# The order of VectorE's adds and low parts in the steps of the MLP's second layer

## The chip, the cores and the metric

One core of a Trainium2 chip runs the whole step. The metric is device time in microseconds (us), the median of the timed runs. The core's engines have their own instruction streams and meet only through semaphores: TensorE (PE in rows, its weight loads PEld), VectorE (DVE), ScalarE (ACT), GpSimd (POOL), and SyncE (SP), which issues most transfers.

## The reference

The kernel is one decoder step: latent attention and gated linear attention side by side, an output projection, and a squared-ReLU MLP between two layer norms, for 1024 prompt tokens and 8 new ones. All of it is float32. The change touches the end, `h @ w2` and its sum with the residual:

```python
def post_block(x, mix, ln1_g, ln1_b, w1, w2, ln2_g, ln2_b):
    x = layer_norm(ALPHA * x + mix, ln1_g, ln1_b)
    h = jnp.square(jax.nn.relu(x @ w1)) @ w2
    return layer_norm(ALPHA * x + h, ln2_g, ln2_b)
```

## The kernel before

Activations lie transposed: 128 partitions of features, 1032 tokens along a row (T), halves of 516 (TH), blocks of 258 (BW). A float32 product is made of three matmuls: each operand is split into a high part, rounded by ScalarE, and a low part, the rest, subtracted by VectorE; high·high, low·high and high·low are summed in PSUM.

The second layer uses Strassen's scheme in Winograd's form: seven products, P1 to P7, in place of eight, over combinations of the hidden blocks and of quadrants of w2 that were stored before. The hidden dimension (16 pairs of tiles, the last two left for the layer after) is cut into four groups of 2, 4, 4 and 4 pairs. That gives 28 steps, x = 0 to 27, product by product within a group (`ORDER` P1, P6, P7, P5, P4, P2, P3). Steps 0 to 6 are small (operands of 1032 and 1024 columns), steps 7 to 27 large (2064 and 2048). Step 7 is the first large one.

Step x goes through these hands:

- SyncE loads its two raw operands (L2698, L2701) into one of two staging buffers, w2 first, hidden block second. It may do so once both low parts of step x-2 are made (L2692).
- ScalarE makes the high parts (L2712, L2713), when the load has landed and TensorE has finished step x-3.
- VectorE makes the low parts, `dve_prep_h` (L2719) and `dve_prep_w` (L2725), when the high part is there. Both count on `pb_lo`.
- TensorE (`pe_steps`, L2750) waits for both, then makes four products d = 0 to 3, one PSUM slot each. Slot d must have been emptied by step x-1 (`step_free`, L2664).
- VectorE adds each product to a running sum in SBUF (L2799 in group 0, where it also scales the residual; L2801 later), and that frees the slot. In steps 0 to 2 ScalarE copies instead (L2766).

VectorE's stream is written out by hand in `dve_steps`: at step x first the low parts of step x+2, then the four adds of step x. In the last seven steps whole accumulators are joined too (`joined`, L2776, 2064 columns); the seventh join, P4 + P7, stands before the adds of step 25. At step 26 the low parts of four blocks of the remaining hidden tiles (`hid_split_lo`, L2861) stand before the adds, at step 27 those of the remaining w2 rows (`w2c_split_lo`, L2871).

GpSimd sums the accumulators' columns (`pool_y_sums`, L2902): three adds after join 6, three after step 25's last add, four after step 26's and four after step 27's. After step 27 TensorE takes the first two of these sums for a mean (L2924), and then runs the last layer (L2952), which starts once step 27's third slot is free.

Of the kernel before, what the change touches and what calls it, by code (L numbers as in the profile page):

```python
# [13 lines left out]
ALU = mybir.AluOpType  # L14
ACT = mybir.ActivationFunctionType
AX = mybir.AxisListType
F32 = mybir.dt.float32
# [19 lines left out]
ALPHA = 2.0 ** 0.25  # L37
# [38 lines left out]
def hymba_step(nc, a, out, scratch, zs, hvs, w2s):  # L76

    with ExitStack() as ctx:
        def sem(name):
            return ctx.enter_context(nc.semaphore(name))  # L80

        def sb(at, name, shape, dt=F32):

            assert at % 8 == 0, name
            with nc.sbuf_tensor(name + "_below", [P, at], F32):
                with nc.sbuf_tensor(name, shape, dt) as t:
                    return t
# [62 lines left out]
        def plink(pool, ins):  # L150

            steps["pool"] += 1
            ins.then_inc(pool_step, 1)
            pool.wait_ge(pool_step, steps["pool"])
# [98 lines left out]
        ds = Banks("score_bank", [6], [("xm", b) for b in range(3)] + [("u", u) for u in range(NU)])  # L253
# [1588 lines left out]
        zs_stored, zb_loaded, w1early_loaded, ONE_IN = x_loaded[3], x_loaded[4], x_loaded[5], 16  # L1842
# [439 lines left out]
        def slot(s):  # L2282
            return psum[:, 2 * s:2 * s + 2, 0:BW]

        def two(t):
            return t.rearrange("p (s c) -> p s c", s=2)
# [342 lines left out]
        STEPS = [(g, p) for g in range(len(GROUPS)) for p in ORDER]  # L2629
        NS = len(STEPS)  # L2630
        LAST7 = NS - 7
# [15 lines left out]
        def staging(x):  # L2647
            if x < 7:
                i = 1 + (x - 1) % 2 if x else 0
                return stw0[i], sth0[i]  # L2650
            return stw[x % 2], sth[x % 2]

        def var_of(x):
            return (1, 0, 2)[x % 3]
# [3 lines left out]
        pb_hi, pb_lo, y_mm, PB = mwa_hi, mwa_lo, pa_mm, NPROD  # L2658
        acc_done, y_copied, y_added = (sem(n) for n in ("y_sums_done", "y_copied", "y_added"))

        def step_copied(x):
            return x < 3

        def step_free(eng, x, d):  # L2664

            copies = sum(step_copied(e) for e in range(x))
            if step_copied(x):
                eng.wait_ge(y_copied, 4 * copies + d + 1)
            else:
                eng.wait_ge(y_added, 4 * (x - copies) + d + 1)  # L2670


        def group_of(x):
            return GROUPS[STEPS[x][0]]

        def acc_of(p):
            return acc[:, 4 * ACC_OF[p]:4 * ACC_OF[p] + 4, :]
# [37 lines left out]
        def dve_prep_h(dve, x):  # L2715

            G, r, (ws, hs) = group_of(x)[1], var_of(x), staging(x)
            dve.wait_ge(pb_hi, PB + 2 * x + 1)
            dve.tensor_tensor(vhl[r][:, 0:TH * G], hs[:, 0:TH * G], vhh[r][:, 0:TH * G].bitcast(F32), ALU.subtract).then_inc(pb_lo, 1)  # L2719

        def dve_prep_w(dve, x):

            G, r, (ws, hs) = group_of(x)[1], var_of(x), staging(x)
            dve.wait_ge(pb_hi, PB + 2 * x + 2)
            dve.tensor_tensor(vwl[r][:, 0:512 * G], ws[:, 0:512 * G], vwh[r][:, 0:512 * G].bitcast(F32), ALU.subtract).then_inc(pb_lo, 1)  # L2725
# [42 lines left out]
        def dve_steps(dve):  # L2768
            A = {p: acc_of(p) for p in ORDER}
            Z_OF = {"P5": 1, "P3": 2, "P4": 3, "P2": 4}  # L2770

            def joined(p, q, n):

                if n:
                    dve.wait_ge(acc_done, n)
                dve.tensor_tensor(A[p], A[p], A[q], ALU.add).then_inc(acc_done, 1)  # L2776

            for x in range(NS):
                g, p = STEPS[x]
                if 3 <= x + 2 < NS:  # L2780
                    dve_prep_h(dve, x + 2)
                    dve_prep_w(dve, x + 2)
                if x == LAST7 + 4:
                    joined("P4", "P7", 5)
                if x == NS - 2:
                    hid_split_lo(dve)
                if x == NS - 1:
                    w2c_split_lo(dve)
                for d in range(4):
                    if step_copied(x):  # L2790
                        break
                    y = two(acc_of(p)[:, d, :])
                    if d == 0 and g == 0:
                        dve.wait_ge(zb_loaded, ONE_IN + 16 * Z_OF[p])
                    if d == 0 and x == LAST7 + 4:
                        dve.wait_ge(acc_done, 7)
                    dve.wait_ge(y_mm, PB + 4 * x + d + 1)
                    if g == 0:
                        dve.scalar_tensor_tensor(y, y, -ALPHA if p == "P3" else ALPHA, slot(d), ALU.mult, ALU.add).then_inc(y_added, 1)  # L2799
                    else:  # L2800
                        dve.tensor_tensor(y, y, slot(d), ALU.add).then_inc(y_added, 1)  # L2801
                if LAST7 <= x < LAST7 + 4:
                    step_free(dve, x, 3)
                if x == LAST7:
                    joined("P2", "P1", 0)
                if x == LAST7 + 1:
                    joined("P1", "P6", 1)
                if x == LAST7 + 2:
                    joined("P7", "P1", 2)
                    joined("P3", "P1", 0)  # L2810
                if x == LAST7 + 3:
                    joined("P3", "P5", 4)
                    joined("P5", "P7", 5)


        NC = 4
# [3 lines left out]
        hch, hcl = (sb(VR_AT[0] + i * NC * T, f"last_hid_{n}", [P, NC, T], F32R) for i, n in enumerate(("hi", "lo")))  # L2820
# [6 lines left out]
        HC_BASE, WC_BASE = PB + 2 * NS, PB + 2 * NS + NC  # L2827
# [16 lines left out]
        def hid_tile(k):  # L2844
            return hv[:, 2 * k:2 * k + 2, :]
# [9 lines left out]
                ins = act.activation(wcjunk[:, k, :, :], w2c_tile(w2c, k), ACT.Copy, scale=-1.0 / D, accum_out=wmean[:, k:k + 1])  # L2855
            alink(act, ins)

        def hid_split_lo(dve):
            for k in range(NC):
                dve.wait_ge(pb_hi, HC_BASE + k + 1)  # L2860
                dve.tensor_tensor(two(hcl[:, k, :]), hid_tile(k), two(hch[:, k, :]).bitcast(F32), ALU.subtract).then_inc(pb_lo, 1)  # L2861

        def w2c_split_hi(act):
            act.wait_ge(y_mm, PB + 4 * (NS - 1))
# [3 lines left out]
        def w2c_split_lo(dve):  # L2868
            for k in range(NC):
                dve.wait_ge(pb_hi, WC_BASE + k + 1)  # L2870
                dve.scalar_tensor_tensor(w2c_tile(wcl, k), w2c_tile(w2c, k), wmean[:, k:k + 1], w2c_tile(wch, k).bitcast(F32), ALU.add, ALU.subtract).then_inc(pb_lo, 1)  # L2871
# [24 lines left out]
        def pool_y_sums(pool):  # L2896
            def part(h, ms, first):
                s = ysum[:, h * TH:(h + 1) * TH]
                for i, m in enumerate(ms):
                    if first and i == 0:  # L2900
                        continue
                    ins = pool.tensor_tensor(s, acc[:, KD * h + ms[0], :] if first and i == 1 else s, acc[:, KD * h + m, :], ALU.add)  # L2902
                    if first or i < len(ms) - 1:
                        plink(pool, ins)
                return ins

            pool.wait_ge(acc_done, 6)
            part(1, range(4, 8), True)
            step_free(pool, NS - 3, 3)
            part(0, range(4, 8), True)  # L2910
            step_free(pool, NS - 2, 3)
            part(0, range(4), False).then_inc(ysum_done, 1)
            step_free(pool, NS - 1, 3)
            part(1, range(4), False).then_inc(ysum_done, 1)
# [142 lines left out]
        PE = [pe_project, pe_gla, pe_mla_in, pe_mla, pe_out, pe_hidden, pe_steps, pe_last]  # L3057
        AC = [act_project, act_gla, act_mla_in, act_mla, act_out, act_hidden, act_steps, act_last]
        DV_ = [dve_gla_early, dve_project, dve_gla, dve_mla_in, dve_mla, dve_out, dve_hidden, dve_steps, dve_last]

        block = ctx.enter_context(nc.Block())
# [21 lines left out]
        @block.gpsimd  # L3083
        def _(pool):
            pool_project(pool)
            pool_gla(pool)
            pool_out(pool)
            pool_y_sums(pool)
            pool_last(pool)
# [93 lines left out]
```

## Time and profile before

| what | value |
|---|---|
| timed runs, median (lowest, highest) | 1357.07 us (1356.28, 1357.45) |
| span of the profiled execution | 1357.1 us |
| TensorE busy | 1272.0 us, 94% |
| VectorE busy | 846.9 us, 62% |
| ScalarE busy | 564.7 us, 42% |
| GpSimd busy | 172.4 us, 13% |
| mean granted TensorE clock | 0.968 of full speed |

The profiled execution has no time of its own beside its span; the span of 1357.1 us is the median of the timed runs within rounding, so nothing is added around it. An engine's "idle before" in a row is time in which it waited, and the name after the arrow is what ended that wait. Clock 1.00 is 2.4 GHz, 0.50 is 1.2 GHz.

### The profile page before, as it was taken

How to read it: one execution, taken by the hardware profiler on the slowest of the kernel's cores; microseconds unless marked ns; L12 is line 12 of the kernel's file. 1: busy time of each engine (PE TensorE's matmuls, PEld its weight loads, DVE VectorE, ACT ScalarE, POOL GpSimd, SP SyncE). 2: the span in 40 equal slices, each digit the busy share in tenths (PEclk: the TensorE clock that was granted, in tenths of full speed). 3: DMA queues.
4: the chain of work that ended last, by engine and by line, in shares of the span. 5: the costliest groups of instructions: out<-in, count | busy, mean ns of one | idle time of the engine just before them, and what ended most of it. 6: DMA issues, size and time to landing. Idle time of an engine off the chain costs nothing. (4 is left out here: it accounts for less than half of the span.)

```text
span 1357.1 us, 24773 instructions
## 1 busy us (share of the span) xinstructions
PE 1272.0 (94%) x9778; PEld 1188.9 (88%) x9778; DVE 846.9 (62%) x1356; ACT 564.7 (42%) x933; POOL 172.4 (13%) x216
## 2 busy tenths in 40 slices
PE   7999998999988997899999799999998999999896
PEld 7987787888767776799999799999998999999896
DVE  4212222345597776576797777777757666668978
ACT  3212323133645445635654445445464333333425
POOL 3424333010000000023100000000000000000653
PEclk9999998999889998999999899999999999999998
DMA  7748888333312002153226676766698655554103
GB/s 287 229 138 287 280 272 283 109 94 94 104 39 51 10 1 94 32 168 99 79 87 237 218 282 235 267 238 235 244 311 307 212 187 188 184 181 145 53 9 118
DMA packets 110713, 226.92 MB, mean 167 GB/s; under 512 B 12756, under 2 KB 60134, under 8 KB 106503
## 3 DMA queue, kind: packets, MB, share of 16 engines
q1 hardware_dynamic: 104454, 208.56, 44.8%
q0 software_dynamic: 6144, 16.79, 4.0%
q8 instruction: 77, 1.26, 0.4%
q14 instruction: 38, 0.30, 0.1%
HBM read 165.54 MB, written 58.73 MB: 165 GB/s over the span
## 5 line engine op out<-in xcount | busy, mean ns | idle before, releaser
L2750 PE MATMUL psum<-step_hid_hi,step_w_hi 128*128 128x258 f32 x784 | 159.2, 284 | 7.9 <-DVE y_sums L2799 3.8
L355 PE MATMUL psum<-xTh,win_hi 128*128 128x344 f32 (+1 forms) x432 | 149.7, 347 | 9.6 <-DVE xTl L408 9.6
L2750 PE MATMUL psum<-step_hid_hi,step_w_lo 128*128 128x258 f32 x784 | 158.5, 284 | 0.0
L2750 PE MATMUL psum<-step_hid_lo,step_w_hi 128*128 128x258 f32 x784 | 157.8, 283 | 0.0
L355 PE MATMUL psum<-xTl,win_hi 128*128 128x344 f32 (+1 forms) x432 | 141.3, 327 | 0.0
L355 PE MATMUL psum<-xTh,win_lo 128*128 128x344 f32 (+1 forms) x432 | 141.1, 327 | 0.0
L2750 PEld LDWEIGHTS psum<-step_hid_hi,step_w_hi 128*128 128x128 f32 x784 | 122.7, 191 | 8.8 <-DVE step_w_lo L2725 4.1
L2750 PEld LDWEIGHTS psum<-step_hid_hi,step_w_lo 128*128 128x128 f32 x784 | 122.0, 190 | 0.0
L2750 PEld LDWEIGHTS psum<-step_hid_lo,step_w_hi 128*128 128x128 f32 x784 | 121.5, 190 | 0.0
L2401 PE MATMUL psum<-x_t_hi,w_variant_hi 128*128 128x258 f32 x512 | 104.9, 287 | 11.8 <-DVE product_sums L2495 10.9
L355 PEld LDWEIGHTS psum<-xTh,win_hi 128*128 128x128 f32 (+1 forms) x432 | 83.2, 193 | 24.8 <-issue 24.3
L2401 PE MATMUL psum<-x_t_lo,w_variant_hi 128*128 128x258 f32 x512 | 104.8, 287 | 0.0
L2401 PE MATMUL psum<-x_t_hi,w_variant_lo 128*128 128x258 f32 x512 | 104.2, 285 | 0.0
L2712 ACT ACTIVATE step_hid_hi<-step_hid_raw 128x2064 fp32r<-128x2064 f32 x21 | 40.6, 1933 | 151.9 <-PE psum L2750 140.1
L1924 PE MATMUL psum<-mix_hi,wout_split 128*128 128x258 f32 x512 | 93.9, 284 | 1.2 <-DVE mix_lo L2074 1.2
L2401 PEld LDWEIGHTS psum<-x_t_hi,w_variant_hi 128*128 128x128 f32 x512 | 80.6, 192 | 12.7 <-issue 12.7
L2801 DVE TENSOR_TENSOR y_sums<-y_sums,psum 128x516 f32<-128x516 f32 x84 | 55.5, 687 | 52.5 <-PE psum L2750 52.5
L270 POOL DMA_DIRECT2D v_pages<-in_pages x128 | 68.8, 538 | 118.8 <-issue 112.8
L355 PEld LDWEIGHTS psum<-xTl,win_hi 128*128 128x128 f32 (+1 forms) x432 | 83.1, 192 | 0.4
L355 PEld LDWEIGHTS psum<-xTh,win_lo 128*128 128x128 f32 (+1 forms) x432 | 83.1, 192 | 0.2
L2902 POOL TENSOR_TENSOR y_column_sums<-y_sums 128x516 f32<-128x516 f32 x2 | 5.4, 2724 | 597.4 <-DVE y_sums L2776 595.9
L1924 PEld LDWEIGHTS psum<-mix_hi,wout_split 128*128 128x128 f32 x512 | 79.6, 189 | 1.5 <-DVE mix_lo L2074 1.4
(406 smaller groups left out, 3026.7 us busy)
## 6 DMA issues: line engine op xcount, KB each, us to landing
hid_rows<-hid_variants SPq DMA_DIRECT2D x14, 1806.0 KB, 6.9
step_hid_raw<-hid_rows SPq DMA_DIRECT2D x21, 1032.0 KB, 7.6
k_pages<-in_pages SPq DMA_DIRECT2D x128, 160.0 KB, 3.1
v_pages<-in_pages POOLq DMA_DIRECT2D x128, 128.0 KB, 4.3
w_raw<-in_w SPq DMA_DIRECT2D x16, 1024.0 KB, 5.2
step_w_raw<-w_sums SPq DMA_DIRECT2D x12, 1024.0 KB, 5.1
step_w_raw<-in_w SPq DMA_DIRECT2D x9, 1024.0 KB, 5.3
win_raw<-in_w_in SPq DMA_DIRECT2D x17, 512.0 KB, 6.9
```

The costliest lines, as they stand in the source:

```text
L270: eng.dma_start(dst[:, u % 2, j, :], src).then_inc(done[u % 2], 16)
L355: mm = pe.matmul(psum[0:M, 3 * (m % 2) + b, 0:BLK], w[:, m % 2, k, 0:M], x[:, k, b * BLK:(b + 1) * BLK], start=(k == 0 and i == 0), stop=( ...
L1924: mm = pe.matmul(out_bank(KD * b + m), wohl[:, i, part, w], mx[:, k, :], start=(i == 0 and n == 0), stop=(i == KD - 1 and n == 2))
L2401: mm = pe.matmul(o[:, s, :], w[:, k * P:(k + 1) * P], x[:, k, xv_cols(s)], start=(not more and k == 0 and i == 0), stop=(k == 3 and i == 2 ...
L2712: act.activation(vhh[r][:, 0:TH * G], hs[:, 0:TH * G], ACT.Copy).then_inc(pb_hi, 1)
L2750: mm = pe.matmul(slot(d)[:, s, :], wt[r][:, w], ht[r][:, TH * f + s * BW:TH * f + (s + 1) * BW], start=(f == 0 and i == 0), stop=(f == G - ...
L2801: dve.tensor_tensor(y, y, slot(d), ALU.add).then_inc(y_added, 1)
L2902: ins = pool.tensor_tensor(s, acc[:, KD * h + ms[0], :] if first and i == 1 else s, acc[:, KD * h + m, :], ALU.add)
```

## The change

VectorE's adds are put into a function of their own (`add_y`), and the order is written per step:

- step 5: adds 0 and 1, low hidden part of step 7, adds 2 and 3, low w2 part of step 7;
- step 6: all four adds, then both low parts of step 8;
- step 25: adds 0 and 1, low hidden part of step 27, adds 2 and 3, low w2 part, then the join P4 + P7;
- step 26: one block of the last hidden tiles' low parts, one add, and so on in turn;
- all other steps as before.

GpSimd's second group of sums waits for that join in place of step 25's last add. No instruction is added or taken away.

```diff
@@ -2775,30 +2775,52 @@
                     dve.wait_ge(acc_done, n)
                 dve.tensor_tensor(A[p], A[p], A[q], ALU.add).then_inc(acc_done, 1)
 
+            def add_y(x, d):
+                g, p = STEPS[x]
+                if step_copied(x):
+                    return
+                y = two(acc_of(p)[:, d, :])
+                if d == 0 and g == 0:
+                    dve.wait_ge(zb_loaded, ONE_IN + 16 * Z_OF[p])
+                dve.wait_ge(y_mm, PB + 4 * x + d + 1)
+                if g == 0:
+                    dve.scalar_tensor_tensor(y, y, -ALPHA if p == "P3" else ALPHA, slot(d), ALU.mult, ALU.add).then_inc(y_added, 1)
+                else:
+                    dve.tensor_tensor(y, y, slot(d), ALU.add).then_inc(y_added, 1)
+
+            def add_ys(x, ds=range(4)):
+                for d in ds:
+                    add_y(x, d)
+
             for x in range(NS):
-                g, p = STEPS[x]
-                if 3 <= x + 2 < NS:
+                if x == 5:
+                    add_ys(x, (0, 1))
+                    dve_prep_h(dve, x + 2)
+                    add_ys(x, (2, 3))
+                    dve_prep_w(dve, x + 2)
+                elif x == 6:
+                    add_ys(x)
                     dve_prep_h(dve, x + 2)
                     dve_prep_w(dve, x + 2)
-                if x == LAST7 + 4:
+                elif x == LAST7 + 4:
+                    add_ys(x, (0, 1))
+                    dve_prep_h(dve, x + 2)
+                    add_ys(x, (2, 3))
+                    dve_prep_w(dve, x + 2)
+                    step_free(dve, x, 3)
                     joined("P4", "P7", 5)
-                if x == NS - 2:
-                    hid_split_lo(dve)
-                if x == NS - 1:
+                elif x == NS - 2:
+                    for d in range(4):
+                        hid_split_lo(dve, d)
+                        add_y(x, d)
+                elif x == NS - 1:
                     w2c_split_lo(dve)
-                for d in range(4):
-                    if step_copied(x):
-                        break
-                    y = two(acc_of(p)[:, d, :])
-                    if d == 0 and g == 0:
-                        dve.wait_ge(zb_loaded, ONE_IN + 16 * Z_OF[p])
-                    if d == 0 and x == LAST7 + 4:
-                        dve.wait_ge(acc_done, 7)
-                    dve.wait_ge(y_mm, PB + 4 * x + d + 1)
-                    if g == 0:
-                        dve.scalar_tensor_tensor(y, y, -ALPHA if p == "P3" else ALPHA, slot(d), ALU.mult, ALU.add).then_inc(y_added, 1)
-                    else:
-                        dve.tensor_tensor(y, y, slot(d), ALU.add).then_inc(y_added, 1)
+                    add_ys(x)
+                else:
+                    if 3 <= x + 2:
+                        dve_prep_h(dve, x + 2)
+                        dve_prep_w(dve, x + 2)
+                    add_ys(x)
                 if LAST7 <= x < LAST7 + 4:
                     step_free(dve, x, 3)
                 if x == LAST7:
@@ -2855,10 +2877,9 @@
                 ins = act.activation(wcjunk[:, k, :, :], w2c_tile(w2c, k), ACT.Copy, scale=-1.0 / D, accum_out=wmean[:, k:k + 1])
             alink(act, ins)
 
-        def hid_split_lo(dve):
-            for k in range(NC):
-                dve.wait_ge(pb_hi, HC_BASE + k + 1)
-                dve.tensor_tensor(two(hcl[:, k, :]), hid_tile(k), two(hch[:, k, :]).bitcast(F32), ALU.subtract).then_inc(pb_lo, 1)
+        def hid_split_lo(dve, k):
+            dve.wait_ge(pb_hi, HC_BASE + k + 1)
+            dve.tensor_tensor(two(hcl[:, k, :]), hid_tile(k), two(hch[:, k, :]).bitcast(F32), ALU.subtract).then_inc(pb_lo, 1)
 
         def w2c_split_hi(act):
             act.wait_ge(y_mm, PB + 4 * (NS - 1))
@@ -2906,7 +2927,7 @@
 
             pool.wait_ge(acc_done, 6)
             part(1, range(4, 8), True)
-            step_free(pool, NS - 3, 3)
+            pool.wait_ge(acc_done, 7)
             part(0, range(4, 8), True)
             step_free(pool, NS - 2, 3)
             part(0, range(4), False).then_inc(ysum_done, 1)
```

On VectorE around steps 4 to 7, before: `step_hid_lo0`/`step_w2_lo0` are the low parts of step 7, `lo2` those of step 8, `lo1` with 1032 columns those of step 6; `y_sums<-y_sums,psum` are adds.

```order
L2799 SCALAR_TENSOR_TENSOR y_sums<-y_sums,psum 128x516 x4
L2719 TENSOR_TENSOR step_hid_lo1<-step_hid_first2,step_hid_hi1 128x1032
L2725 TENSOR_TENSOR step_w2_lo1<-step_w2_first2,step_w2_hi1 128x1024
L2799 SCALAR_TENSOR_TENSOR y_sums<-y_sums,psum 128x516 x4
L2719 TENSOR_TENSOR step_hid_lo0<-step_hid_raw1,step_hid_hi0 128x2064
L2725 TENSOR_TENSOR step_w2_lo0<-step_w2_raw1,step_w2_hi0 128x2048
L2799 SCALAR_TENSOR_TENSOR y_sums<-y_sums,psum 128x516 x4
L2719 TENSOR_TENSOR step_hid_lo2<-step_hid_raw0,step_hid_hi2 128x2064
L2725 TENSOR_TENSOR step_w2_lo2<-step_w2_raw0,step_w2_hi2 128x2048
```

The same place after the change:

```order
L2787 SCALAR_TENSOR_TENSOR y_sums<-y_sums,psum 128x516 x4
L2719 TENSOR_TENSOR step_hid_lo1<-step_hid_first2,step_hid_hi1 128x1032
L2725 TENSOR_TENSOR step_w2_lo1<-step_w2_first2,step_w2_hi1 128x1024
L2787 SCALAR_TENSOR_TENSOR y_sums<-y_sums,psum 128x516 x6
L2719 TENSOR_TENSOR step_hid_lo0<-step_hid_raw1,step_hid_hi0 128x2064
L2787 SCALAR_TENSOR_TENSOR y_sums<-y_sums,psum 128x516 x2
L2725 TENSOR_TENSOR step_w2_lo0<-step_w2_raw1,step_w2_hi0 128x2048
L2787 SCALAR_TENSOR_TENSOR y_sums<-y_sums,psum 128x516 x4
L2719 TENSOR_TENSOR step_hid_lo2<-step_hid_raw0,step_hid_hi2 128x2064
L2725 TENSOR_TENSOR step_w2_lo2<-step_w2_raw0,step_w2_hi2 128x2048
L2719 TENSOR_TENSOR step_hid_lo1<-step_hid_raw1,step_hid_hi1 128x2064
```

The adds of step 5 (two of the x6, and the x2) have moved ahead of step 7's low w2 part, and those of step 6 (x4) ahead of both low parts of step 8; the order from step 7 on is as it was.

On VectorE from the joins after step 24 on, before: `step_hid_lo1` is step 27's low part, `last_hid_lo` that of the last layer's hidden tiles, `y_sums<-y_sums` a join.

```order
L2776 TENSOR_TENSOR y_sums<-y_sums 128x2064 x2
L2719 TENSOR_TENSOR step_hid_lo1<-step_hid_raw1,step_hid_hi1 128x2064
L2725 TENSOR_TENSOR step_w2_lo1<-step_w2_raw1,step_w2_hi1 128x2048
L2776 TENSOR_TENSOR y_sums<-y_sums 128x2064
L2801 TENSOR_TENSOR y_sums<-y_sums,psum 128x516 x4
L2861 TENSOR_TENSOR last_hid_lo<-hid_variants,last_hid_hi 128x1032 x4
L2801 TENSOR_TENSOR y_sums<-y_sums,psum 128x516 x4
L2871 SCALAR_TENSOR_TENSOR last_w2_lo<-last_w2_raw,w2_row_means,last_w2_hi 128x2x512 x4
L2801 TENSOR_TENSOR y_sums<-y_sums,psum 128x516 x4
```

The same place after the change:

```order
L2776 TENSOR_TENSOR y_sums<-y_sums 128x2064 x2
L2789 TENSOR_TENSOR y_sums<-y_sums,psum 128x516 x2
L2719 TENSOR_TENSOR step_hid_lo1<-step_hid_raw1,step_hid_hi1 128x2064
L2789 TENSOR_TENSOR y_sums<-y_sums,psum 128x516 x2
L2725 TENSOR_TENSOR step_w2_lo1<-step_w2_raw1,step_w2_hi1 128x2048
L2776 TENSOR_TENSOR y_sums<-y_sums 128x2064
L2882 TENSOR_TENSOR last_hid_lo<-hid_variants,last_hid_hi 128x1032
L2789 TENSOR_TENSOR y_sums<-y_sums,psum 128x516
L2882 TENSOR_TENSOR last_hid_lo<-hid_variants,last_hid_hi 128x1032
L2789 TENSOR_TENSOR y_sums<-y_sums,psum 128x516
```

The adds of step 25 stand around step 27's low hidden part, its low w2 part and the seventh join follow them, and the adds of step 26 stand singly between the last hidden blocks.

## Rows read from the trace of the kernel before

**Rows 1.** Page, busy time, share of the span, instructions of TensorE.

```profile
PE 1272.0 (94%) x9778; PEld 1188.9 (88%) x9778; DVE 846.9 (62%) x1356; ACT 564.7 (42%) x933; POOL 172.4 (13%) x216
```

**Rows 2.** Timeline, TensorE: start, length, work, idle before and its releaser.

```profile
1040.32 0.48 PE L2750 MATMUL psum<-step_hid_hi,step_w_hi 128*128 128x258 f32 x2 [2.93 <-DVE y_sums L2799]
...
1047.14 0.48 PE L2750 MATMUL psum<-step_hid_hi,step_w_hi 128*128 128x258 f32 x2 [0.83 <-DVE y_sums L2799]
...
1269.80 0.48 PE L2750 MATMUL psum<-step_hid_hi,step_w_hi 128*128 128x258 f32 x2 [3.58 <-DVE y_sums L2801]
...
1294.45 1.03 PE L2924 MATMUL psum<-y_column_sums,consts 128*128 128x258 f32 x4
...
1295.13 0.47 PE L2952 MATMUL psum<-last_hid_hi,last_w_hi 128*128 128x258 f32 x1
```

**Rows 3.** Timeline, VectorE, steps 4 to 7.

```profile
1031.65 0.69 DVE L2799 SCALAR_TENSOR_TENSOR y_sums<-y_sums,psum 128x516 f32<-128x516 f32 x1 [0.24 <-PE psum L2750]
...
1035.06 2.31 DVE L2719 TENSOR_TENSOR step_hid_lo<-step_hid_raw,step_hid_hi 128x2064 fp32r<-128x2064 f32 x1 [2.72 <-ACT step_hid_hi L2712]
...
1039.48 2.49 DVE L2799 SCALAR_TENSOR_TENSOR y_sums<-y_sums,psum 128x516 f32<-128x516 f32 x4
...
1053.76 1.29 DVE L2801 TENSOR_TENSOR y_sums<-y_sums,psum 128x516 f32<-128x516 f32 x2
```

**Rows 4.** Timeline, ScalarE: high parts of steps 9, 10, last layer.

```profile
1047.37 1.94 ACT L2712 ACTIVATE step_hid_hi<-step_hid_raw 128x2064 fp32r<-128x2064 f32 x1 [5.18 <-DMA step_hid_raw<-hid_rows]
...
1058.99 1.93 ACT L2712 ACTIVATE step_hid_hi<-step_hid_raw 128x2064 fp32r<-128x2064 f32 x1 [7.88 <-PE psum L2750]
...
1266.31 3.93 ACT L2851 ACTIVATE last_hid_hi<-hid_variants 128x1032 fp32r<-128x1032 f32 x4 [7.80 <-PE psum L2750]
...
1283.21 4.28 ACT L2866 ACTIVATE last_w_hi<-last_w_raw,w_row_means 128x1024 fp32r<-128x1024 f32 x4 [8.81 <-PE psum L2750]
```

**Rows 5.** DMA issues, hidden blocks of steps 9 and 10: KB, us to landing.

```profile
step_hid_raw<-hid_rows SPq DMA_DIRECT2D x1, 1032.0 KB, 7.3
...
step_hid_raw<-hid_rows SPq DMA_DIRECT2D x1, 1032.0 KB, 8.8
```

**Rows 6.** Timeline, VectorE, steps 25 to 27.

```profile
1260.00 2.30 DVE L2719 TENSOR_TENSOR step_hid_lo<-step_hid_raw,step_hid_hi 128x2064 fp32r<-128x2064 f32 x1
...
1262.22 3.39 DVE L2725 TENSOR_TENSOR step_w_lo<-step_w_raw,step_w_hi 128x2048 fp32r<-128x2048 f32 x1
...
1265.53 3.39 DVE L2776 TENSOR_TENSOR y_sums<-y_sums 128x2064 f32<-128x2064 f32 x1
...
1268.96 2.50 DVE L2801 TENSOR_TENSOR y_sums<-y_sums,psum 128x516 f32<-128x516 f32 x4
...
1271.37 7.98 DVE L2861 TENSOR_TENSOR last_hid_lo<-hid_variants,last_hid_hi 128x1032 fp32r<-128x1032 f32 x4
...
1283.15 0.69 DVE L2801 TENSOR_TENSOR y_sums<-y_sums,psum 128x516 f32<-128x516 f32 x1 [2.00 <-PE psum L2750]
...
1284.40 8.73 DVE L2871 SCALAR_TENSOR_TENSOR last_w_lo<-last_w_raw,w_row_means,last_w_hi 128x1024 fp32r<-128x1024 f32 x4 [0.55 <-ACT last_w_hi L2866]
...
1293.06 2.48 DVE L2801 TENSOR_TENSOR y_sums<-y_sums,psum 128x516 f32<-128x516 f32 x4
```

**Rows 7.** Timeline, GpSimd: column sums.

```profile
1260.17 3.29 POOL L2902 TENSOR_TENSOR y_column_sums<-y_sums 128x516 f32<-128x516 f32 x1 [595.88 <-DVE y_sums L2776]
...
1283.99 8.06 POOL L2902 TENSOR_TENSOR y_column_sums<-y_column_sums,y_sums 128x516 f32<-128x516 f32 x4 [5.73 <-DVE y_sums L2801]
...
1295.62 5.43 POOL L2902 TENSOR_TENSOR y_column_sums<-y_column_sums,y_sums 128x516 f32<-128x516 f32 x4 [3.57 <-DVE y_sums L2801]
```

**Rows 8.** Windows, TensorE: busy, granted clock, DMA share.

```profile
360.00:380.00 20.00, 18.02 (x87) 0.50 0.48 139
...
1040.30:1047.00 6.70, 6.00 (x48) 1.00 0.90 317
...
1271.10:1274.50 3.40, 3.40 (x18) 0.50 0.00 0
```

## The prediction

> **What bounds the kernel now.** I read the page's busy shares first. TensorE is busy for 1272.0 of 1357.1 us and every other engine for far less [rows 1], so time can come only from stretches in which TensorE waits or is slow. Then the timeline of TensorE through the second layer. Three rows there show idle time and name what ended it: 2.93 us before step 6, 0.83 before step 7, 3.58 before step 26, all released by an add of VectorE [rows 2]. From step 8 to step 25 the engine doesn't stop: ScalarE is released by the end of step 7 at 1058.99 and by the end of step 25 at 1266.31 [rows 4], which is 207.32 us for 18 steps, 11.52 each. Step 26 ends at 1283.21 [rows 4], so it took 16.90, or 5.38 too much. 3.58 of that is the idle time; the other 1.80 is the clock, 0.50 (1.2 GHz) from 1271.1 to 1274.5 [rows 8], soon after the gap.
>
> The cause is to be seen on VectorE. Step 5's first product was ready long before its add at 1039.48, but both low parts of step 7 stood in front, and the first of them waited 2.72 us for ScalarE [rows 3]. At step 25 two low parts and the join stood in front of the adds, from 1260.00 to 1268.96 [rows 6].
>
> **The first large steps.** A small step is half a large one, 5.76, so its four products come 1.44 apart. Step 4's last product released VectorE at 1031.65 [rows 3], so step 5's come at about 1033.1, 1034.5, 1036.0 and 1037.4 (estimates). An add takes 0.62 (2.49 for four), a large low part 2.2 [rows 3]. In the new order: adds 0 and 1 are done by 1035.2; the low hidden part, whose high part was there at 1035.06 [rows 3], by 1037.4; adds 2 and 3 by 1038.7; the low w2 part by 1040.9. TensorE needs step 5's first add at 1037.4: the 2.93 goes. Step 7 needs its low w2 part (1040.9) and step 6's first add (1041.5) at 1043.2, when step 6 ends: the 0.83 goes. Step 7 starts at 1047.14 - 3.76 = 1043.4 and ends at 1054.9.
>
> What is late next: the low w2 part of step 7 ends at 1040.9 in place of 1039.5, 1.4 later, since it now stands behind four adds, two of which wait for TensorE. Behind it SyncE waits with step 9's load, and that load is a chain of its own: ScalarE waited 5.18 us for it and began at 1047.37 [rows 4], VectorE's low parts of step 9 came behind, and behind those the adds of step 7, which the change leaves there. Their first began at 1053.76 [rows 3]; now 1055.2, done 1055.8. Step 8 needs it, so TensorE, free at 1054.9, idles about 1 us and starts step 8 at 1055.9. Before, it started at 1047.14 + 11.52 = 1058.7. **Gain 2.8**, not 3.8.
>
> The load that no row shows is step 9's at its new time. It landed in 7.3 us, step 10's in 8.8 [rows 5]. I take 7.3, since it is the same transfer at the same place in the queue, behind the same others. With 8.8 the gain is 1.3; with a load early enough to leave no gap it is 3.8. Step 10's own load is issued later too: step 8's low parts now follow step 6's last add (about 1043.9) and end near 1048.4. But ScalarE waited 7.88 us for TensorE, not for that load, before it could start on step 10 [rows 4]; 8.8 after issue it lands at 1057.6, and step 9 starts only at 1067.4. From there each step has the spare it had, and I cost the shift at nothing.
>
> **The last steps.** Step 25's products are ready at 1257.8, 1260.7, 1263.5 and 1266.3, counting back from 1266.31 by 2.88. VectorE, free at 1260.0, does adds 0 and 1 (1261.3), the low hidden part (1263.6), add 2 (1264.2), then waits 2.1 us for add 3 (1266.9), a new wait; behind it stand the low w2 part (1269.1), the join (1271.3), and behind those ScalarE's row sums of w2 (1.1 us spare), GpSimd's second sums, and the hidden blocks. TensorE finds add 0 done 5 us early: the 3.58 goes and, with no gap, the 1.80 of low clock. Step 26 ends at 1277.8, step 27 at 1289.1, if nothing else is late.
>
> So the question is whether VectorE can follow to the hand-over, where the last layer (first matmul 1295.13 before [rows 2]) needs the w2 low parts, step 27's third add and GpSimd's sum. Here GpSimd slows VectorE: the low w2 part of step 27 took 3.39 beside its sums [rows 6], where a part of that size took 2.31 without [rows 3]; four blocks took 7.98 and four w2 rows 8.73 [rows 6], and GpSimd's own four sums 8.06 beside these against 5.43 beside work out of PSUM [rows 7]. That reads as taking turns, about 1.1 us each. Adds read PSUM and kept their 0.62. With turns: join done 1271.3; in each of four rounds a block takes 1.15, then its add 0.62 runs while GpSimd has its 1.1, so a round is 2.3 but for the last, and the fourth add is done at 1280.0. GpSimd's first three sums, one before, one behind the low hidden part and one in VectorE's new wait, end at about 1266.1, before the low w2 part, which is therefore not held. The four w2 rows, held in turn, run from 1280.0 to 1288.0 (ScalarE has each high part before), adds 0 to 2 to 1289.8, GpSimd's fourth sum to 1289.1. TensorE, there at 1289.1, takes the means for 0.7 us as before and starts the last layer at about 1289.9. **Gain 5.2.** The cover is thin, 0.2 us; each us that VectorE is later costs one.
>
> The Trainium skill, SBUF — State Buffer, section "Who interferes with whom", says that a VectorE instruction with two SBUF inputs contends with GpSimd's reads for the whole instruction, and one with at most one such input does not. By that rule the adds between the blocks hide GpSimd's turns, and the sum stays; held in full on every block, as if the adds hid nothing, it would be that of the first rival.
>
> Sum: 2.8 + 5.2 = 8.0. Against the profiled span of 1357.1, which equals the median of the timed runs, that gives 1349.1. The rest of the last layer keeps its places from its first matmul on.
>
> **The rivals.**
> *VectorE bounds the hand-over.* The blocks took 7.98 for four with the first one free, so a held one takes (7.98 - 1.15) / 3 = 2.28. If the adds hide nothing, four rounds of 2.28 + 0.62 end at 1282.9, the rows at 1291.6, the third add at 1293.5: the last layer starts 1.6 early, total 4.4, 1352.7. TensorE would then idle 4.4 us, more than the 3.58 after which its clock fell; with 1.80 for that, 1354.5. For it: the thin cover. Against it: the adds at their own 0.62, and the 5.43.
> *The load takes the place of the wait.* At 8.8 us for step 9 the first part is worth 1.3: 1350.6. For it: step 9's chain was already the one VectorE waited on. Against: 7.3 was measured in that very place.
> *Slower: the clock falls and stays low.* The place is the new idle time before step 8. Between 360 and 380 us TensorE was at 0.50 for the whole stretch although busy for 18.02 of 20 [rows 8]. A low stretch costs half its length; a 20 us one, 10 us, gives 1359.1, and from 16 us on the change loses. Against it: after the longer gap of 2.93 the clock was 1.00 through step 6 [rows 8], and after 3.58 it fell for 3.4 us only. The Trainium skill, TensorE: Matmul & The Clock Gate, section "HAM oscillation — how this bites in real kernels", warns that idle gaps between matmul groups re-throttle the engine; the trace agrees for the gap before step 26, not for that before step 6.
> *Nothing happens.* The adds move but TensorE finds another wait of the same length at both places: 1357.1. Against it: at both places the low parts for the coming step lie long done, and only the add's slot was awaited.
>
> **How the numbers follow.** Forecast 0.56 (1347.9 to 1350.2: all 3.8 of the first part, to 1 us lost at the hand-over), the load 0.16, the hand-over 0.2, nothing 0.04, slower 0.04. About 0.2%, 2.7 us, is what a measurement of this kernel can tell from no change, so faster means below 1354.4: forecast, load and nearly all of the hand-over, 0.90; same 0.07; slower 0.03. The range goes from 1347.5 to 1353.0, which takes in the hand-over without its clock and leaves out its far end.
>
> **What would show it.** On TensorE no idle row before steps 6, 7 and 26, one of about 1 us before step 8 released by an add; ScalarE's ends of steps 25 and 26 11.5 apart, and clock 1.00 between; the last layer's first matmul about 8.0 earlier, with less than 0.5 us idle before it. VectorE: step 7's low w2 part done 1.4 later, blocks of about 1.7 with their hold, and a wait of about 2 us before step 25's fourth add. It is wrong if step 9's load lands past 8.8, if TensorE idles over 2 us at the hand-over, or if the clock is at 0.50 in a stretch that had 1.00.

## The result and the profile after

Seven runs of each kernel, and two more comparisons in the course of the experiments:

| kernel | median, us (runs) | ratio to the kernel before, 95% interval |
|---|---|---|
| before, with the first result | 1356.95 (7) | |
| changed, first result | 1349.37 (7) | 0.9929 [0.9907, 0.9952] |
| changed, second comparison | 1349.76 (10) | 0.9946 [0.9925, 0.9967] |
| changed, third comparison | 1348.32 (6) | 0.9935 [0.9909, 0.9960] |

The change makes the kernel faster: none of the three intervals reaches 1. Over all runs on record, the mean of 50 runs of the kernel before is 1357.3 us (standard error 0.4) and that of 23 runs of the changed one 1348.9 (0.7): 8.4 less, with 0.8 of error. The forecast was 8.0 less.

The profiled execution spans 1350.4 us and was timed at 1352.55. In the runs that list both, the time is 1.6 to 3.7 us longer than the span, 1.9 on average. So "nothing is added around it", as was read from the span and the median before, doesn't hold.

TensorE first, the timeline of the changed kernel, to be laid beside [rows 2]. Three idle rows were there before steps 6, 7 and 26. Now there is one in the large steps, before step 8, and the last two rows are the means and the first matmul of the last layer.

```profile
1055.78 0.36 PE L2750 MATMUL psum<-step_hid_hi,step_w_hi 128*128 128x258 f32 x1 [2.54 <-DVE y_sums L2789]
...
1287.68 1.10 PE L2945 MATMUL psum<-y_column_sums,consts 128*128 128x258 f32 x4
...
1288.44 0.47 PE L2973 MATMUL psum<-last_hid_hi,last_w_hi 128*128 128x258 f32 x1
```

The 2.93, 0.83 and 3.58 are gone, as said. The new gap was forecast at about 1 us and is 2.54. The windows of TensorE in the same trace (length, busy, granted clock, DMA share, GB/s) show what followed it, and that step 26 is without its slow stretch [rows 8]:

```profile
1057.00:1060.40 3.40, 3.40 (x18) 0.50 1.05 398
...
1264.90:1276.40 11.50, 11.50 (x98) 1.00 0.01 1
```

After the new gap the clock stood at 0.50 for 3.4 us; after step 25 it stayed at 1.00.

VectorE around steps 5 to 7, to be laid beside [rows 3]:

```profile
1030.16 0.69 DVE L2787 SCALAR_TENSOR_TENSOR y_sums<-y_sums,psum 128x516 f32<-128x516 f32 x1 [0.33 <-PE psum L2750]
...
1031.68 0.69 DVE L2787 SCALAR_TENSOR_TENSOR y_sums<-y_sums,psum 128x516 f32<-128x516 f32 x1 [0.82 <-PE psum L2750]
...
1033.81 2.31 DVE L2719 TENSOR_TENSOR step_hid_lo<-step_hid_raw,step_hid_hi 128x2064 fp32r<-128x2064 f32 x1
...
1036.04 1.28 DVE L2787 SCALAR_TENSOR_TENSOR y_sums<-y_sums,psum 128x516 f32<-128x516 f32 x2
...
1037.24 2.28 DVE L2725 TENSOR_TENSOR step_w_lo<-step_w_raw,step_w_hi 128x2048 fp32r<-128x2048 f32 x1
...
1039.44 1.88 DVE L2787 SCALAR_TENSOR_TENSOR y_sums<-y_sums,psum 128x516 f32<-128x516 f32 x3
...
1054.94 2.49 DVE L2789 TENSOR_TENSOR y_sums<-y_sums,psum 128x516 f32<-128x516 f32 x4
```

Everything there is 1.5 us earlier than before (step 4's last add began at 1030.16, not 1031.65), because of stretches upstream that the change doesn't touch. With these 1.5 us put back, the rows are the forecast's: add 0 of step 5 at 1033.2 (1033.1), the low w2 part of step 7 done at 1041.0 (1040.9). But step 7's first add begins at 1054.94, or 1056.4 with the 1.5 us put back, where 1055.2 was forecast. ScalarE's rows [rows 4] and the DMA issue [rows 5] tell why:

```profile
1048.55 1.93 ACT L2712 ACTIVATE step_hid_hi<-step_hid_raw 128x2064 fp32r<-128x2064 f32 x1 [7.63 <-DMA step_hid_raw<-hid_rows]
...
1055.00 1.93 ACT L2712 ACTIVATE step_hid_hi<-step_hid_raw 128x2064 fp32r<-128x2064 f32 x1 [2.71 <-DMA step_hid_raw<-hid_rows]
...
1264.94 3.96 ACT L2873 ACTIVATE last_hid_hi<-hid_variants 128x1032 fp32r<-128x1032 f32 x4 [7.80 <-PE psum L2750]
...
1276.45 4.28 ACT L2887 ACTIVATE last_w_hi<-last_w_raw,w_row_means 128x1024 fp32r<-128x1024 f32 x4 [3.39 <-PE psum L2750]
```

```profile
step_hid_raw<-hid_rows SPq DMA_DIRECT2D x1, 1032.0 KB, 8.6
```

Step 9's load took 8.6 us in place of 7.3, ScalarE's start on it came that much later, and all of the chain behind it. The row at 1055.00 shows that step 10's load, too, was now waited for, 2.71 us, but without harm. The last two rows are the ends of steps 25 and 26: 11.51 apart, where they were 16.90 apart.

VectorE in the last steps, to be laid beside [rows 6], and GpSimd's four sums [rows 7]:

```profile
1258.63 1.28 DVE L2789 TENSOR_TENSOR y_sums<-y_sums,psum 128x516 f32<-128x516 f32 x2
...
1264.88 0.69 DVE L2789 TENSOR_TENSOR y_sums<-y_sums,psum 128x516 f32<-128x516 f32 x1 [2.02 <-PE psum L2750]
...
1267.69 2.30 DVE L2776 TENSOR_TENSOR y_sums<-y_sums 128x2064 f32<-128x2064 f32 x1
...
1269.91 1.23 DVE L2882 TENSOR_TENSOR last_hid_lo<-hid_variants,last_hid_hi 128x1032 fp32r<-128x1032 f32 x1
...
1271.05 0.68 DVE L2789 TENSOR_TENSOR y_sums<-y_sums,psum 128x516 f32<-128x516 f32 x1
...
1271.65 1.75 DVE L2882 TENSOR_TENSOR last_hid_lo<-hid_variants,last_hid_hi 128x1032 fp32r<-128x1032 f32 x1
...
1278.44 7.99 DVE L2892 SCALAR_TENSOR_TENSOR last_w_lo<-last_w_raw,w_row_means,last_w_hi 128x1024 fp32r<-128x1024 f32 x4
...
1286.35 2.48 DVE L2789 TENSOR_TENSOR y_sums<-y_sums,psum 128x516 f32<-128x516 f32 x4
```

```profile
1278.66 8.94 POOL L2923 TENSOR_TENSOR y_column_sums<-y_column_sums,y_sums 128x516 f32<-128x516 f32 x4 [1.84 <-DVE y_sums L2789]
```

The wait for step 25's fourth product is 2.02 (2.1 forecast), the join runs in 2.30, not 3.39, a block takes 1.23 when free and 1.75 when GpSimd's turn is partly behind an add (1.7 forecast), the w2 rows 7.99, and TensorE passes from its last product to the means and the last layer without a gap.

Two stretches split the span so that what happens upstream drops out. The first goes from step 4's last add on VectorE to ScalarE's release by the end of step 25: 1266.31 - 1031.65 = 234.66 before, 1264.94 - 1030.16 = 234.78 after. The second goes from there to the last layer's first matmul: 28.82 before, 23.50 after. So in this execution the last steps gave 5.3, the first large steps nothing, and 1.5 came from upstream; the sum, 6.7, is the difference of the spans.

### The profile page after: what moved, and what is told of

It reads as the page before. It is cut to its first block and busy times, and to the rows that moved or that the text cites. A ratio compares the mean times of both kernels' runs of the same rounds, so it can differ in the third digit from the quotient of the medians.

```text
span 1350.4 us, 24773 instructions
## 1 busy us (share of the span) xinstructions
PE 1271.1 (94%) x9778; PEld 1186.6 (88%) x9778; DVE 840.9 (62%) x1356; ACT 564.9 (42%) x933; POOL 169.7 (13%) x216
## 5 line engine op out<-in xcount | busy, mean ns | idle before, releaser
L2401 PEld LDWEIGHTS psum<-x_t_lo,w_variant_hi 128*128 128x128 f32 x512 | 80.7, 193 | 0.0
```

Source lines behind the costliest of these rows:

```text
L2401: mm = pe.matmul(o[:, s, :], w[:, k * P:(k + 1) * P], x[:, k, xv_cols(s)], start=(not more and k == 0 and i == 0), stop=(k == 3 and i == 2 ...
```

## The experiments

They are timed beside the kernel before on the same chip, except for four that have one profiled execution each, and so no interval. "First stretch" and "second stretch" are the two defined above; where an add is held up on VectorE, the first stretch is counted from the time at which step 4's last product was ready.

**The first part alone (e1_first).** Steps 25 and 26 and GpSimd's wait go back:

```diff
                 elif x == LAST7 + 4:
-                    add_ys(x, (0, 1))
                     dve_prep_h(dve, x + 2)
-                    add_ys(x, (2, 3))
                     dve_prep_w(dve, x + 2)
-                    step_free(dve, x, 3)
                     joined("P4", "P7", 5)
+                    dve.wait_ge(acc_done, 7)
+                    add_ys(x)
...
-                        add_y(x, d)
+                    add_ys(x)
...
-            pool.wait_ge(acc_done, 7)
+            step_free(pool, NS - 3, 3)
```

> The change at steps 5 and 6 alone; steps 25 and 26 and GpSimd's waits as before. Theory A (the first part gives almost nothing, since step 9's load is issued 1.4 us later, takes over 8 us, and step 8 then waits for the add behind step 9's low parts): from step 4's last product on VectorE to the end of step 25 on ScalarE 234.7 us where the load takes 8.5 and the clock falls after the gap, 233.0 where it does not fall, against 234.7 before; the time 0 to 2 us less than before. Rival B (the forecast's 2.8 holds and the profiled execution was an exception): 231.9, the time 2.8 less. From step 25's end to the last layer's first matmul 28.8 as before by both.

Median 1354.26 of 12 runs, ratio 0.9979 [0.9959, 0.9999]: a small gain. In the trace step 9's load took 7.4 us. TensorE's timeline has a gap of 1.64 before step 8, and the old one before step 26:

```profile
1053.05 0.36 PE L2750 MATMUL psum<-step_hid_hi,step_w_hi 128*128 128x258 f32 x1 [1.64 <-DVE y_sums L2789]
...
1264.22 0.36 PE L2750 MATMUL psum<-step_hid_hi,step_w_hi 128*128 128x258 f32 x1 [3.58 <-DVE y_sums L2789]
```

The window of TensorE from the one to the other (length, busy, granted clock, DMA share, GB/s):

```profile
1053.00:1264.00 211.00, 207.60 (x1728) 1.00 0.51 181
```

The clock was 1.00 from that gap to step 26, and the first stretch took 232.42, 2.2 less than before: near rival B's 231.9 in an execution with a short load. Nor did the clock fall after the 3.58 before step 26 this time, so the second stretch took 27.23, not the 28.8 that both expected.

**The last part alone (e2_last).** The branches for steps 5 and 6 are taken out:

```diff
-                if x == 5:
...
-                elif x == 6:
...
-                elif x == LAST7 + 4:
+                if x == LAST7 + 4:
```

> The change at steps 25 and 26 and GpSimd's new wait alone; steps 5 and 6 as before. Theory A: the whole gain sits here. From step 25's end to the last layer's first matmul 23.5 us against 28.8 before, no idle row before step 26; idle rows of 2.9 and 0.8 before steps 6 and 7 as before; the time 5.3 less than before, within 2 of the changed kernel. Rival B: the same 5.3, but then the changed kernel is 2.8 faster than this one. Rival C (the two parts need each other): less than 4.

Median 1351.87 of 12 runs, 0.9971 [0.9951, 0.9990]. The gaps before steps 6 and 7 were there, 2.94 and 0.82, and none before step 26. The first stretch took 234.68, the second 23.50; ScalarE's two releases by the ends of steps 25 and 26 are 11.51 apart:

```profile
1259.29 3.94 ACT L2864 ACTIVATE last_hid_hi<-hid_variants 128x1032 fp32r<-128x1032 f32 x4 [7.80 <-PE psum L2750]
...
1270.80 4.28 ACT L2878 ACTIVATE last_w_hi<-last_w_raw,w_row_means 128x1024 fp32r<-128x1024 f32 x4 [3.41 <-PE psum L2750]
```

So the last part doesn't need the first one, and gives its 5.3 in full (the mean of its runs is 5.0 below that of the kernel before on the same chip, error 1.1). Rival C falls. The changed kernel's mean there is 2.6 (error 1.3) below this one, which by time speaks for rival B; the part on why the prediction was right or wrong comes back to this.

**Step 7's adds 0 and 1 ahead of step 9's low parts (e3_step7).**

```diff
+                elif x == 7:
+                    add_ys(x, (0, 1))
+                    dve_prep_h(dve, x + 2)
+                    dve_prep_w(dve, x + 2)
+                    add_ys(x, (2, 3))
```

> The changed kernel, and at step 7 adds 0 and 1 stand ahead of step 9's low parts, adds 2 and 3 behind. Theory A: step 8 no longer waits for step 9's load, so no idle row before step 8 and no clock of 0.50 in the large steps; from step 4's last product to the end of step 25 230.9 us (234.7 less 3.8); the time 3.8 less than the changed kernel where its clock fell, 2.2 where not. Rival D (TensorE then waits a step later, for step 9's own low parts): an idle row before step 9, and 232 to 234.

Median 1347.93 of 6 runs, 0.9930 [0.9903, 0.9958]; once more, as e8_step7_again:

> The version with step 7's adds 0 and 1 ahead of step 9's low parts, once more. Theory: no idle row before steps 6, 7, 8, 9 or 26 and no clock of 0.50 between; 230.5 from step 4's last product to the end of step 25, 23.5 on to the last layer; 9.5 us less time than the kernel before, 3 to 4 less than the changed one. Rival (the first run was lucky): 232 to 235 in the first stretch.

1348.13 of 6, 0.9939 [0.9917, 0.9961]. The windows of TensorE of the second trace, from before step 4 to the last layer (length, busy, granted clock, DMA share, GB/s):

```profile
1015.00:1255.00 240.00, 240.00 (x2002) 1.00 0.58 204
...
1255.00:1281.00 26.00, 26.00 (x219) 1.00 0.00 1
```

TensorE is busy for all of 240 and 26 us at full clock, in both traces alike; the first stretch took 230.49, the second 23.50. In the first trace step 9's load took 8.5 us, and no gap came of it:

```profile
1045.74 1.93 ACT L2712 ACTIVATE step_hid_hi<-step_hid_raw 128x2064 fp32r<-128x2064 f32 x1 [7.60 <-DMA step_hid_raw<-hid_rows]
```

So step 8 had waited for that load only by way of the add behind its low parts; rival D falls. By time the version is 1.5 us better than the changed kernel on the same two chips (means 1347.7 of 12 runs and 1349.2 of 16, error 0.9), which is not clear of noise and less than the 3 to 4 expected.

**The changed kernel again (a_again, a_third).**

> The changed kernel once more, beside the others on one chip. Theory A: step 9's load takes 7.3 to 8.8 us, the gap before step 8 is 1.0 to 2.6, and the clock falls after some of these gaps only: 233.0 or 234.7 from step 4's last product to the end of step 25. From step 25's end to the last layer 23.5. The time 5 to 7.5 less than before. Rival B: 8.0 less, with a gap near 1.0.

The load took 8.9 us, and TensorE's timeline in a_again shows a gap of 2.71 before step 8:

```profile
1053.01 0.55 PE L2750 MATMUL psum<-step_hid_hi,step_w_hi 128*128 128x258 f32 x1 [2.71 <-DVE y_sums L2789]
```

The window around the gap's end (length, busy, granted clock, DMA share, GB/s) was slow for twice as long as in the first trace:

```profile
1052.30:1059.10 6.80, 6.09 (x28) 0.50 0.87 296
```

The first stretch took 236.16, 1.5 more than before. The ratios are in the first table.

> The changed kernel for the comparison on one chip. Theory: gap before step 8 1.5 to 2.8, the clock falling only where the gap is over 2.5; 5 to 7 us less time than the kernel before.

Here the load took 8.2 us, the gap was 1.96, the clock stayed at 1.00, and the first stretch took 232.67. The 2.5 of the expectation is read from the gaps before step 8 alone; elsewhere the clock fell after 2.28 us (e4_blocks) and not after 2.93 (before) or 2.94 (e2_last).

**The blocks not interleaved (e4_blocks, one execution).** Step 26's adds come behind all four blocks:

```diff
                     for d in range(4):
                         hid_split_lo(dve, d)
-                        add_y(x, d)
+                    add_ys(x)
```

> The changed kernel with the four last hidden blocks in one piece ahead of step 26's four adds, as before the change. Theory (GpSimd and VectorE take turns on work between SBUF tiles, and an add out of PSUM hides GpSimd's turn): blocks 8.0 us for four in place of 6.4 plus hidden turns, step 26's last add 2 later, the w2 rows and GpSimd's sums 2 later, TensorE idle 1 to 2 us at the hand-over, and 25.4 us from step 25's end to the last layer's first matmul against 23.5. Rival (the hand-over has slack and the interleaving is idle): 23.5.

The second stretch took 27.43, 3.9 more than with the interleaving and 2 more than I expected, since the loss sits elsewhere. VectorE's blocks and adds:

```profile
1269.85 7.98 DVE L2882 TENSOR_TENSOR last_hid_lo<-hid_variants,last_hid_hi 128x1032 fp32r<-128x1032 f32 x4
...
1277.75 2.48 DVE L2789 TENSOR_TENSOR y_sums<-y_sums,psum 128x516 f32<-128x516 f32 x4
```

TensorE at step 27's start:

```profile
1278.57 0.55 PE L2750 MATMUL psum<-step_hid_hi,step_w_hi 128*128 128x258 f32 x1 [2.28 <-DVE y_sums L2789]
```

Step 27's first product needs step 26's first add, which now comes behind 7.98 us of blocks. TensorE idled 2.28 us before step 27, not at the hand-over, and its clock was at 0.50 after that. The prediction gave the interleaving the merit of hiding GpSimd's turns; that it also frees step 26's slots in time was overlooked.

**The join ahead of the adds (e5_join, one execution).**

```diff
                 elif x == LAST7 + 4:
+                    joined("P4", "P7", 5)
+                    dve.wait_ge(acc_done, 7)
                     add_ys(x, (0, 1))
...
-                    joined("P4", "P7", 5)
```

GpSimd's wait goes back to step 25's last add with it.

> The changed kernel with the join P4 + P7 back ahead of step 25's adds, and GpSimd's wait back on those adds. Theory (VectorE waits 2 us for step 25's fourth product anyway, and TensorE needs the first add only when step 26 starts): no idle row before step 26, and 23.5 us from step 25's end to the last layer, as in the changed kernel; the join's move is worth nothing by itself. Rival (the join was what held step 26): an idle row of 1 us or more before step 26, and over 24.5.

The second stretch took 23.73, and the ends of steps 25 and 26 on ScalarE are 11.52 apart:

```profile
1266.75 3.94 ACT L2873 ACTIVATE last_hid_hi<-hid_variants 128x1032 fp32r<-128x1032 f32 x4 [7.80 <-PE psum L2750]
...
1278.27 2.19 ACT L2887 ACTIVATE last_w_hi<-last_w_raw,w_row_means 128x1024 fp32r<-128x1024 f32 x2 [3.41 <-PE psum L2750]
```

The join's move is worth 0.2 us at the most.

**Fewer sums on GpSimd (e6_sums, one execution).** After step 26 one sum is made in place of four; three accumulators are left out of the mean.

```diff
-            part(0, range(4), False).then_inc(ysum_done, 1)
+            part(0, range(1), False).then_inc(ysum_done, 1)
```

> The changed kernel, where GpSimd makes one in place of four column sums after step 26 (three accumulators are left out of the mean). Theory (turns): the four w2 rows of the last layer take 5.7 us (four of 1.15 and one turn of 1.1) in place of 8.0, step 27's adds wait for TensorE's products, and 23.5 from step 25's end to the last layer, since TensorE is the bound there. Rival (the rows are slow by themselves): 8.0 for four.

VectorE's four w2 rows:

```profile
1273.64 5.91 DVE L2892 SCALAR_TENSOR_TENSOR last_w_lo<-last_w_raw,w_row_means,last_w_hi 128x1024 fp32r<-128x1024 f32 x4
```

5.91 in place of 7.99, and 23.43 in the second stretch. The three sums left out were worth 2.1 us on VectorE: the rows are slow by GpSimd's turns. The stretch hardly moved, so TensorE is the bound at the hand-over.

**The kernel before again (b_again, one execution).**

> The kernel before, unchanged, once more. Theory: step 9's hidden block takes between 7.3 and 9 us from issue to ScalarE's start on it, whatever the order of the adds, so the 7.3 on which the forecast was built was one draw; the idle rows before steps 6, 7 and 26 are 2.9, 0.8 and 3.6 again; the clock after the last of them falls or not, so 28.8 or 27.2 us from step 25's end to the last layer. Rival (the load is slower in the changed kernel): 7.4 again.

TensorE's timeline, before steps 6 and 26:

```profile
1042.16 0.36 PE L2750 MATMUL psum<-step_hid_hi,step_w_hi 128*128 128x258 f32 x1 [3.17 <-DVE y_sums L2799]
...
1272.14 0.55 PE L2750 MATMUL psum<-step_hid_hi,step_w_hi 128*128 128x258 f32 x1 [3.58 <-DVE y_sums L2801]
```

The gap before step 6 was 3.17, this time the clock fell after it, and the 0.83 before step 7 wasn't there; the second stretch took 29.93 with a clock down for 6.8 us. Step 9's load took at most 7.9 (ScalarE was released by TensorE). That leaves open whether the load is slower in the changed kernel: with the old order at steps 5 and 6 it was 7.4, at most 7.9, and 8.8 (e2_last); with the new one 7.3 to 8.9 in ten traces.

**Step 9's load earlier (e7_low7).**

```diff
                     dve_prep_h(dve, x + 2)
-                    add_ys(x, (2, 3))
                     dve_prep_w(dve, x + 2)
+                    add_ys(x, (2, 3))
```

> The changed kernel, but at step 5 step 7's low w2 part comes ahead of adds 2 and 3, so step 9's load is issued 1.2 us earlier. Theory (the gap before step 8 is step 9's load, its high and low part and one add, 7.2 us from ScalarE's start on the load to step 8): the gap 1.2 less, 0.3 to 1.6 in place of 1.5 to 2.8; no clock of 0.50 behind it; 231.5 to 232.5 us from step 4's last product to the end of step 25, where the changed kernel had 232.2 to 236.2; 2 us less time than the changed kernel on average. Rival (the load lands when it lands, and only adds in front of step 9's low parts help): gap 1.5 to 2.8 as before.

TensorE's timeline, before step 8:

```profile
1049.74 0.36 PE L2750 MATMUL psum<-step_hid_hi,step_w_hi 128*128 128x258 f32 x1 [0.85 <-DVE y_sums L2789]
```

The load took 8.5, the gap is 0.85, the clock 1.00 behind it, the first stretch 231.8: the theory. The time, median 1348.85 of 9, 0.9939 [0.9916, 0.9961], does not tell it from the changed kernel (means 1348.5 in both, error 1.9), where 2 us less was expected.

The seven traces with the change at steps 5 and 6 and step 9's low parts in their old place give the chain in numbers:

| trace | step 9's load, issue to ScalarE, us | gap before step 8 | clock at 0.50 behind it | first stretch |
|---|---|---|---|---|
| e1_first | 7.4 | 1.64 | none | 232.4 |
| e5_join | at most 7.7 | 1.49 | none | 232.2 |
| a_third | 8.2 | 1.96 | none | 232.7 |
| changed | 8.6 | 2.54 | 3.4 | 234.8 |
| e6_sums | 8.8 | 2.71 | 3.4 | 234.9 |
| e4_blocks | 8.8 | 2.81 | 3.4 | 235.1 |
| a_again | 8.9 | 2.71 | 6.8 | 236.2 |

The gap grows with the load, by about 1.1 us from 7.4 to 8.9. After the four gaps of 2.54 to 2.81 the clock fell, after the three of 1.49 to 1.96 it did not.

## Why the prediction was right or wrong

*What bounds the kernel, and where the gaps come from:* right; all three gaps went.

*The last steps, 5.2:* right, 5.3, and by its own steps: the wait of 2 us, the turns, the join no longer held, the hand-over at almost no spare. What the interleaving does was seen in part only (e4_blocks).

*The first large steps, 2.8:* the chain was right, the term was mis-sized. "I take 7.3, since it is the same transfer at the same place in the queue" is the step that failed: one transfer's time in one execution was taken as its time, and 8.8 was kept only as a rival at 0.16. Of thirteen traces eight have loads of 8.2 to 8.9; why it scatters no run shows. The gap is also larger than the sum has it for a short load: 1.64 at 7.4 (e1_first), where the sum gives 1.1. And the fall of the clock was priced there only as a long stretch that loses everything, at 0.04, not as one of 3.4 us that costs 1.7; it came in four of seven traces, and by the prediction's own last sign (0.50 in a stretch that had 1.00) that was wrong. In these seven the gap is 2.3 on average, not 1, and the first stretch takes 234.0, against 234.9 in three with the old order: 0.9, not 2.8.

The times say more, and what was forecast: 2.8 (error 1.1) from the kernel before less e1_first, 2.6 (error 1.3) from e2_last less the changed kernel. An estimate from the runs' spans and mean clocks tells why. Span times mean granted clock is the span as it would be with no low clock, since at 0.50 half of the time is lost. By it the first part is worth 1.3 (error 0.6) and 1.6 (1.0) in the same two comparisons; the rest, 1.4 (1.2) and 1.0 (1.9), is clock anywhere in the kernel. That fits the idle time in the traces, 3.76 gone less 2.3 of new gap, better than the forecast's 2.8. It is rough: for the last part it gives 2.0 and 2.4 (0.8 each), where the rows have 3.58 of idle time. By the same estimate the version of e3_step7 and e8_step7_again is 2.7 (0.9) shorter than the changed kernel, which is about that new gap; more time at the low clock, 1.3 (1.3), hid part of it in the times.

So it is in part luck that the total of 8.4 came so near the 8.0. In the 43 and 23 runs whose clock is listed the estimate gives 4.0 (0.5) without the clock and 4.5 (1.0) of clock; the forecast had 6.2 and 1.8.

*The range, 1347.5 to 1353.0:* too narrow at its lower end. The first ratio puts the changed kernel at 0.9929 x 1357.07 = 1347.4, just below it, with an interval of 3 us to either side; the median of its own runs, 1349.37, lies inside. The mis-sized load doesn't explain this, for it makes the gain smaller; it is scatter that the range left no room for. I built the range on three timings that lay within 1.2 us, and on 0.2% as what a measurement can tell. Runs of the kernel before went from 1350.42 to 1363.90, and a ratio of seven or twelve runs has an interval of 0.4% in all. Most of this scatter goes with TensorE's clock: in the changed kernel's 23 runs the time and the low-clock time worked out from each run's span and mean clock go together with a correlation of 0.90. That low-clock time is 73 us on average with a standard deviation of 8, and at most 6.8 of it stood behind the new gap in any trace, so the greater part lies outside the change. A slip besides: all 3.8 of the first part and the 5.2 give 1348.1, not the 1347.9 written.

*The rivals:* the load's place was taken as foreseen, and in the profiled execution at more than its price; VectorE did not bound the hand-over; the clock fell where the slower rival had it, but only for 3.4 to 6.8 us.

## What to carry to other kernels

Where an engine's stream is written by hand, put first what another engine waits for soonest: an add that frees a slot due now, ahead of operands due a step later. Then follow each thing that got later to the load it gates, and give that load the slowest time that the trace shows for its like, not its own. A gap on TensorE can cost more than itself: here four of seven gaps before step 8 were followed by 3.4 to 6.8 us at half the clock, so a change that leaves one gap of 2.5 us out of three may give nothing at that place. And where times scatter by more than the change is worth, look at the clock of each run before the times are read.

## What was not expected of the hardware

The clock of TensorE after gaps of about the same length: it fell around gaps of 2.28 (e4_blocks, before step 27), 2.54, 2.71, 2.81 and 3.17 us, did not after 2.93 (before) and 2.94 (e2_last), and after 3.58 before step 26 it stayed down for 3.4, 6.8 and 0 us in three executions. And one transfer of 1032 KB between the same places took from 7.3 (e8_step7_again) to 8.9 us (a_again) from issue to use. No run shows what decides either.
